# Layer 1's input rows stored as bf16 and transposed by the loads of each pass, in place of transposes on TensorE

### What is the reference?

```python
def mixer(h, pos, conv_buf, R0, w_in, conv_w, conv_b, ln_w, ln_b, w_pw, gn_w, w_out, log_g):
    z = h @ w_in                                  # [B, T, 7168]
    a, a_gate, g_conv, q, k, v, g_ret = jnp.split(z, [...], axis=-1)   # 1024 each
    u = a * jax.nn.sigmoid(a_gate)
    c, new_buf = causal_dwconv(u, conv_buf, conv_w, conv_b)            # 31 taps
    c = jax.nn.silu(layer_norm(c, ln_w, ln_b)) @ w_pw
    y_conv = jax.nn.silu(g_conv) * c
    o, R = retention(rotary(q), rotary(k) * 128 ** -0.5, v, R0, log_g) # 8 heads, chunks of 64
    o = group_norm(o) * gn_w
    y = jnp.concatenate([y_conv, jax.nn.silu(g_ret) * o], axis=-1) @ w_out
    return y, new_buf, R

def trunk(x, ...):                                # D_MODEL = 2048, DEPTH = 2
    for l in range(DEPTH):
        h = rms_norm(x, norm_pre[l])
        y, buf, R = mixer(h, ...)
        x = x + rms_norm(y, norm_post[l])
```

### What was edited?

In pass 4 of layer 0 the scaling on VectorE also multiplies by the norm's weight, laid out as a row on every partition (`wpre`, loaded once), and its bf16 rows are stored to `h1r`, one store of 128 rows a piece. The transposes on TensorE (`tr4`), the copies out of PSUM (`h4`) and the stores of transposed tiles (`h_store4`) are gone. Each load of a tile of layer 1's input in passes 1, 2 and 3 is a transposing transfer of 384 rows of `h1r`. The loads of tiles 0 and 1 for pass 1 are issued in tiles 2 and 3 of pass 4. The bf16 row buffers are two where they were three, and `ccT` is loaded to another place. Layer 0's input is made as before.

```diff
@@ -88,6 +88,8 @@
 O_TB = X0 + 24576
 O_HTM = X0 + 65536
 O_JK = X_U32
+O_WP = O_HTM + 8192
+X_CC = O_WP + 8192
 
 
 WSEQ = ([(0, i, 4 + i) for i in range(8)] + [(0, 16 + i, i) for i in range(4)] +
@@ -201,6 +208,7 @@
     pvec = din("pvec", [2, 128, NPV])
     cwv = din("cwv", [2, 128, 8 * NG * NA * 2])
     wpost = din("wpost", [2, 128, D])
+    wpre = din("wpre", [128, D])
     ccT = din("ccT", [2, 128, 2 * 8 * HS])
     sret = din("sret", [2, 2, H, HD, HD])
     ktab = din("ktab", [128, NK])
@@ -209,7 +217,8 @@
     cbf = din("cbf", [128, 144])
     wb = dint("wb", [2, NSLAB, 128, SLABW], BF16)
     x1 = dint("x1", [NTOK, D], F32)
-    hTd = dint("hTd", [2, NTILE, 128, 16 * NT], BF16)
+    hTd = dint("hTd", [NTILE, 128, 16 * NT], BF16)
+    h1r = dint("h1r", [NTOK, D], BF16)
     ud0 = dint("ud0", [2, 4, 2, 128, 2 * UW0], BF16)
     udn = dint("udn", [2, 4, NTILE, 2, 128, 2 * UW], BF16)
     acd = dint("acd", [2, NTILE, 128, 8 * NT], BF16)
@@ -360,7 +371,8 @@
         ymf = [v16(O_Y + 12288 * i, 16 * NT) for i in range(2)]
         ymv = [x.rearrange("p (m t) -> p m t", m=16) for x in ymf]
         tb = [v32(O_TB + 8192 * i, D) for i in range(5)]
-        hm4 = [v16(O_HTM + 4096 * i, D) for i in range(3)]
+        hm4 = [v16(O_HTM + 4096 * i, D) for i in range(2)]
+        wprb = v32(O_WP, D)
         jk4 = [v16(O_JK + 1024 * i, 512) for i in range(2)]
         xb4 = [v32(8192 * i, D) for i in (10, 8, 9)]
         wpb = v32(8192 * 11, D)
@@ -403,18 +415,6 @@
                     kc = 8 * half + k
                     r = e.transpose(tv[:, k * 128:(k + 1) * 128], hm0[j % 2][:, kc * 128:(kc + 1) * 128], ident)
                 r.then_inc(p_tr0, 1)
-
-            def tr4(n, s, half):
-                x = 2 * (3 * n + s) + half
-                e.wait_ge(v_hm4, 3 * n + s + 1)
-                if x > 1:
-                    e.wait_ge(v_h4, x - 1)
-                tv = bank[6 + x % 2][:].bitcast(BF16)
-                r = None
-                for k in range(8):
-                    kc = 8 * half + k
-                    r = e.transpose(tv[:, k * 128:(k + 1) * 128], hm4[s][:, kc * 128:(kc + 1) * 128], ident)
-                r.then_inc(p_tr4, 1)
 
             def conv(l, n, cb):
                 u = tix(l, n)
...
@@ -747,8 +737,6 @@
                             r = e.matmul(bank[g % 6][:], lhsT=ymv[z][:, kc, s * 128:(s + 1) * 128],
                                          rhs=sl[kc // 8][:, kc % 8, :], start=(kc == 0), stop=(kc == 15))
                         r.then_inc(p_g4, 1)
-                        if l == 0:
-                            tails4(g)
 
             e.wait_ge(d_cb, 16)
             for s in range(NSUB):
@@ -815,17 +803,6 @@
                     e.wait_ge(p_g1, 16 * (n - 1))
                     e.wait_ge(d_hs[n % 2], hs_val(n - 2))
                 h_from(0, 6 + half, s, half, n % 2).then_inc(v_h0, 1)
-
-            def h4(n, s, half):
-                x = 2 * (3 * n + s) + half
-                h = hidx(0, 4, n)
-                e.wait_ge(p_tr4, x + 1)
-                if s == 0 and half == 0:
-                    if n < 2:
-                        e.wait_ge(p_g3, 16 * (NTILE - 2 + n) + 16)
-                    else:
-                        e.wait_ge(d_hs[h % 2], hs_val(h - 2))
-                h_from(1, 6 + x % 2, s, half, h % 2).then_inc(v_h4, 1)
 
             def conv_hist(l):
                 for p in range(4):
@@ -1170,14 +1147,12 @@
                 j = 3 * n + s
                 e.wait_ge(a_x4, j + 1)
                 r = rms(st[:, A_SS + s:A_SS + s + 1], s)
-                e.tensor_scalar(out=hm4[s], in0=tb[tbi(n, s)], scalar1=r, scalar2=None,
-                                op0=ALU.mult).then_inc(v_hm4, 1)
+                if j == 0:
+                    e.wait_ge(d_wpre, 16)
+                e.scalar_tensor_tensor(out=hm4[j % 2], in0=tb[tbi(n, s)], scalar=r, in1=wprb, op0=ALU.mult,
+                                       op1=ALU.mult).then_inc(v_hm4, 1)
 
             def tails4(g):
-                for n, s in due4(0, g - 6):
-                    h4(n, s, 1)
-                for n, s in due4(0, g - 5):
-                    h4(n, s, 0)
                 for n, s in due4(0, g - 1):
                     resid(0, n, s)
                 for n, s in due4(0, g - 3):
@@ -1261,6 +1236,10 @@
                 P = pv[l]
                 b = 4 + cb % 2
                 e.wait_ge(p_cv, 8 * u + cb + 1)
+                if u == NTILE and cb == 0:
+
+                    for i in range(2):
+                        e.wait_ge(d_h1[i], h1_val(NTILE - 1, i))
                 if u > 0:
                     e.wait_ge(a_si, 8 * (u - 1) + cb + 1)
                 if cb < 2:
@@ -1507,23 +1486,22 @@
 
             def x4_stat(n, s):
                 j = 3 * n + s
-                if n > 0:
-                    e.wait_ge(p_tr4, 2 * (j - 3) + 2)
-                e.activation(out=hm4[s], in_=tb[tbi(n, s)], func=AF.Square,
+                if j > 1:
+                    e.wait_ge(d_h1[j % 2], 16 * (j // 2))
+                e.activation(out=hm4[j % 2], in_=tb[tbi(n, s)], func=AF.Square,
                              accum_out=st[:, A_SS + s:A_SS + s + 1]).then_inc(a_x4, 1)
 
-            def h_store4(n):
-                h = hidx(0, 4, n)
-                e.wait_ge(v_h4, 6 * n + 6)
-                e.dma_start(out=hTd[1, n], in_=hTf[h % 2]).then_inc(d_hs[h % 2], 16)
+            def h_rows(n, s):
+                j = 3 * n + s
+                e.wait_ge(v_hm4, j + 1)
+                e.dma_start(out=h1r[128 * j:128 * j + 128, :], in_=hm4[j % 2]).then_inc(d_h1[j % 2], 16)
 
             def tails4(g):
+                for n, s in due4(0, g - 4):
+                    h_rows(n, s)
                 for n, s in due4(0, g - 2):
                     rows_out(0, n, s)
                     x4_stat(n, s)
-                for n, s in due4(0, g - 7):
-                    if s == NSUB - 1:
-                        h_store4(n)
 
             def pass4(l):
                 if l == 0:
@@ -1663,7 +1641,11 @@
 
                 h = hidx(l, ph, n)
                 z = h % 2
-                e.dma_start(out=hTf[z], in_=hTd[l, n]).then_inc(d_hl[z], 16)
+                if l == 0:
+                    e.dma_start(out=hTf[z], in_=hTd[n]).then_inc(d_hl[z], 16)
+                else:
+
+                    e.dma_start_transpose(out=hTb[z], in_=h1r[n * NT:(n + 1) * NT, :]).then_inc(d_hl[z], 16)
 
             def u_out(l, n, p):
                 u = tix(l, n)
@@ -1720,14 +1702,13 @@
                                     e.wait_ge(d_hs[(n - 1) % 2], hs_val(n - 1))
                                     e.wait_ge(d_hs[0], hs_val(NTILE - 1) if n % 2 == 0 else hs_val(n - 1))
                                 h_load(l, 2, 0)
-                            elif l == 1:
-                                if n > 0:
-                                    e.wait_ge(p_g1, 16 * u)
-                                else:
-                                    e.wait_ge(d_hs[hidx(0, 4, NTILE - 1) % 2], hs_val(hidx(0, 4, NTILE - 1)))
+                            elif l == 1 and n > 0:
+                                e.wait_ge(p_g1, 16 * u)
+                                for i in range(2):
+                                    e.wait_ge(d_h1[i], h1_val(n + 1, i))
                                 h_load(l, 1, n + 1)
                         if l == 1 and n == 0 and gi == 10:
-                            e.wait_ge(p_tr4, 6 * NTILE)
+                            e.wait_ge(v_hm4, 3 * NTILE)
                             e.dma_start(out=cwt, in_=cwv[1]).then_inc(d_cw, 16)
                     if T.tails:
                         nc_store(l, n)
@@ -1840,15 +1821,22 @@
                         e.wait_ge(p_g4, 12 * u)
                     if not T.last:
                         ym_load(l, n + 1)
-                    elif l == 0:
-                        e.wait_ge(d_hs[0], hs_val(hidx(0, 4, n - 1)))
-                        h_load(1, 1, 0)
-                        e.dma_start(out=v32(X_AC, 2 * 8 * HS), in_=ccT[1]).then_inc(d_cc, 16)
+                    if l == 0 and n == 0:
+                        e.wait_ge(v_yr, 8 * NTILE)
+                        e.dma_start(out=wprb, in_=wpre).then_inc(d_wpre, 16)
+                    if l == 0 and n in (2, 3):
+
+                        e.wait_ge(p_g3, 16 * NTILE)
+                        for i in range(2):
+                            e.wait_ge(d_h1[i], h1_val(n - 2, i))
+                        h_load(1, 1, n - 2)
+                    if l == 0 and T.last:
+                        e.dma_start(out=v32(X_CC, 2 * 8 * HS), in_=ccT[1]).then_inc(d_cc, 16)
 
             for l in range(2):
                 e.dma_start(out=pv[l][:], in_=pvec[l]).then_inc(d_pv, 16)
             e.dma_start(out=cwt, in_=cwv[0]).then_inc(d_cw, 16)
-            e.dma_start(out=v32(X_AC, 2 * 8 * HS), in_=ccT[0]).then_inc(d_cc, 16)
+            e.dma_start(out=v32(X_CC, 2 * 8 * HS), in_=ccT[0]).then_inc(d_cc, 16)
             e.dma_start(out=kt[:], in_=ktab).then_inc(d_kt, 16)
```

(27 more changed lines are left out.)

### What did one profiled run look like?

One profiled execution on the slowest core, in us unless ns is written; L12 is line 12 of the kernel. 1 busy time (PEld: TensorE's weight loads), 2 busy tenths in 40 slices (PEclk: granted clock), 3 DMA queues, 4 the chain that ended last, 5 costly groups with the idle time before them and its releaser, 6 DMA issues.

```text
span 4922.0 us, 99215 instructions; the slowest of 8 cores (4896.8 to 4922.0 us)
## 1 busy us (share of the span) xinstructions
PE 4789.1 (97%) x34994; PEld 2781.2 (57%) x35212; DVE 2593.3 (53%) x6993; ACT 1645.0 (33%) x4699; POOL 75.8 (2%) x149
## 2 busy tenths in 40 slices
PE   5999999999999999999989999999999999999999
PEld 3566655556665666544446666556666666664444
DVE  4677766666671111377755545666667511113444
ACT  1454544444441111133324444444444311111121
POOL 0000000000000000000000000000000000000000
PEclk8999999999999999999999999999999999999999
DMA  9787854445545455555586445311111432327554
GB/s 214 188 207 211 217 180 99 104 91 101 104 156 139 118 145 127 203 214 210 203 270 168 126 146 154 113 40 41 45 45 41 168 109 84 96 66 247 189 189 154
DMA packets 185733, 703.99 MB, mean 143 GB/s; under 512 B 68256, under 2 KB 113184, under 8 KB 139296
## 3 DMA queue, kind: packets, MB, share of 16 engines
q1 hardware_dynamic: 143968, 338.96, 22.9%
q0 software_dynamic: 14352, 151.04, 14.2%
q10 hardware_dynamic: 26928, 207.63, 12.2%
HBM read 581.32 MB, written 267.26 MB: 172 GB/s over the span
## 4 chain that ended last, share of the span: by engine, by line
PE 82%; DVE 7%; issue 5%; DMA 3%; ACT 2%; SPq 0%; DVEq 0%; ACTq 0%; POOLq 0%
PE bk L389 49%; PE bk L747 12%; PE bk L510 9%; PE bk L716 5%; PE bk L448 2%; DMA arena<-wall 1%; PE bk L563 1%; DVE arena L1201 1%; DVE arena L926 1%; PE bk L586 1%; PE bk L527 1%; PE bk L588 1%; DMA udn<-arena 1%; PE bk L602 1%; PE bk L546 1%
## 5 line engine op out<-in xcount | busy, mean ns | idle before, releaser
L389 PE MATMUL bk<-arena 128*128 128x384 bf16 x16896 | 2825.2, 327 | 18.8 <-DMA arena<-hTd 13.8
L389 PEld LDWEIGHTS bk<-arena 128*128 128x128 bf16 x16896 | 1642.8, 98 | 1115.3 <-issue 46.2
L747 PE MATMUL bk<-arena 128*128 128x512 bf16 x4132 | 913.6, 379 | 4.8
L747 PEld LDWEIGHTS bk<-arena 128*128 128x128 bf16 x4224 | 411.2, 98 | 485.3 <-issue 2.2
L510 PE MATMUL bk<-arena 128*128 128x512 bf16 (+1 forms) x2050 | 464.1, 379 | 7.1 <-issue 0.6
L1152 DVE TENSOR_TENSOR arena<-bk,arena 128x384 bf16<-128x384 f32 x176 | 98.1, 557 | 573.1 <-PE bk L716 573.1
L1544 ACT ACTIVATE arena<-bk 128x512 bf16<-128x512 f32 x264 | 157.0, 595 | 725.7 <-DVE arena L1201 722.9
L510 PEld LDWEIGHTS bk<-arena 128*128 128x128 bf16 (+1 forms) x2176 | 208.6, 99 | 226.8 <-issue 2.3
L1201 DVE TENSOR_TENSOR arena<-bk,arena 128x512 f32<-128x512 f32 x264 | 178.7, 686 | 243.1 <-PE bk L747 243.1
L1141 DVE SCALAR_TENSOR_TENSOR arena<-arena,pv 128x384 bf16<-128x384 bf16 x176 | 107.9, 618 | 333.1 <-ACT arena L1472 330.3
L1472 ACT ACTIVATE arena<-bk 128x384 bf16<-128x384 f32 x168 | 82.5, 492 | 562.2 <-PE bk L389 551.1
(11 more groups left out here) (92 smaller groups left out, 3904.2 us busy)
## 6 DMA issues: line engine op xcount, KB each, us to landing
arena<-hTd SPq DMA_DIRECT2D x55, 1536.0 KB, 8.1
wb<-wall POOLq DMA_DIRECT2D x68, 1024.0 KB, 10.3
arena<-wb POOLq DMA_DIRECT2D x68, 1024.0 KB, 9.7
arena<-xin ACTq DMA_DIRECT2D x66, 1024.0 KB, 8.5
arena<-udn SPq DMA_DIRECT2D x320, 207.8 KB, 4.5
hTd<-arena ACTq DMA_DIRECT2D x22, 1536.0 KB, 11.7
ymd<-arena SPq DMA_DIRECT2D x44, 768.0 KB, 4.2
arena<-ymd SPq DMA_DIRECT2D x22, 1536.0 KB, 9.7
```

The costliest lines, as they stand in the source:

```text
L389: r = e.matmul(bank[b][:, :NT], lhsT=wv[:, kc, cc * 128:(cc + 1) * 128], rhs=hTb[hb][:, kc, :], start=(kc == 0), stop=(kc == 15))
L747: r = e.matmul(bank[g % 6][:], lhsT=ymv[z][:, kc, s * 128:(s + 1) * 128], rhs=sl[kc // 8][:, kc % 8, :], start=(kc == 0), stop=(kc == 15))
```

### How fast was the old version?

| | |
|---|---|
| timed, median | 5852.74 us |
| profiled execution, own time | 4923.71 us |
| its span, slowest core | 4922.0 us |
| spans of the 8 cores | 4896.8 to 4922.0 us |
| granted TensorE clock, mean | 0.993 to 0.996 |
| busy: TensorE matmul, weight load | 97%, 57% |
| busy: VectorE, ScalarE, GpSimd | 53%, 33%, 2% |
| DMA, mean over the span | 143 GB/s |
| chain that ended last | TensorE 82%, VectorE 7%, issue 5%, DMA 3%, ScalarE 2% |

### What was expected?

TensorE was taken to bound the kernel before and after; 33 + 18.5 - 3 = 48.5 us of the profiled 4923.71, 58 us scaled to timed runs, estimated at 50, gave 5802 us, range 5760 to 5870.

### Did it help?

The kernel now needs 1.1% more time.

The changed kernel is slower by 1.1%: ratio 1.0106, 95% interval 1.0085 to 1.0127. The profiled execution after took 4973.19 us where the one of before took 4923.71.

What follows compares the result with a forecast made beforehand.

Steps and rivals of the forecast that it cites:

- Removed transposes give 33 us, all on the path: Pass 4 of layer 0: two blocks of eight transposes cost TensorE 1.0 us a piece; 33 pieces give 33 us back.
- VectorE's longer scaling is off the path: Pass 4 of layer 0: with the copies out of PSUM gone, the longer scaling on VectorE costs no time.
- TensorE bounds it: Pass 4 of layer 0: TensorE's chain is matmul after matmul with transposes between, bounding the kernel before and after.
- A load four times as slow stays hidden: Passes 1 and 3: plain load 8.1 us, tile 48.4 or 52.0 us; four times slower stays hidden, also for what queues behind.
- The strongest way to the other side: Transposing load about 60 us: 12 us more for 11 tiles of pass 1, 8 of pass 3; near 6050 us.
- The wait at the start of layer 1 gives 18.5 us: TensorE's waits there for the tile load and VectorE's copies nearly all go: 17 us waiting, 1.5 us slow clock.
- ScalarE gives back 3 us in the last tile: Last tile of pass 4: ScalarE must wait for a store of rows before the third piece, a loss of 3 us.

### Why was the prediction wrong?

The prediction was 1% faster, a sum of 48.5 us of the profiled 4924. The kernel became 1.1% slower. Two things made the difference, each shown by a run: the expected gain turned into a new wait, and four transposing loads beside bulk traffic stalled ScalarE, the convolution and the weights; these four loads are the measured loss.

**Removed transposes give 33 us, all on the path: wrong, they gave none.** The 528 transposes took 1.0 us of TensorE's time for each of 33 pieces, and that number was right. With every transposing load replaced by a plain one the kernel took 0.9995 of the time before, and TensorE waited 32 us in pass 4, 1.2 us at each of 25 pieces, for ScalarE to release a PSUM bank. The step that failed stood in one clause, that VectorE's longer scaling is off the path. It is on it: VectorE and ScalarE hand each other every piece in a round of 15.19 us, and TensorE's matmuls for a piece take 13.97. Scaling and weighting in one step takes 2.35 us where the scaling alone took 1.28. With the weight left out of that step and all loads plain, the round fell to 14.12 us, pass 4 fell from 492.4 to 461.7 us and the kernel to 0.9936 of the time before. So in pass 4 the forecast gain of 33 us was there to 30.7 us, and the longer scaling took it away.

The trace of before already showed it. Layer 0's pass 4 had hardly any idle time on TensorE, and this was read as "TensorE bounds it". But its VectorE and ScalarE went round by themselves in 14.80 us (median, from one squaring of a finished row to the next, on every core), close to the 14.9 us a piece of TensorE, 491.8 / 33. In 420 us of that pass on core 6 VectorE waited once for TensorE, and for ScalarE every round (us in all, times, longest):

```profile
DVE st L793 <- ACT arena L1512: 43.2, 28, 1.8
DVE arena L1201 <- PE bk L747: 0.5, 1, 0.5
```

Two limits lay within 1% of each other, and taking away one leaves the other. Layer 1's pass 4, whose gapless chain served as the model, has no scaling and no squaring of the finished row. The sum of the round is this: without VectorE's two copies of 1.22 us a piece, and with the short scaling, it is 14.12 us, so the copies gone give 0.68 us, and the longer scaling takes 1.07. The copies give less than their 2.4 us because one of them filled time in which VectorE waits for ScalarE anyway: over 13 rounds it waited 20.0 us for the squaring before the change and 34.7 us with all loads plain, 1.1 us a round more.

By the Trainium skill, VectorE: DVE Perf Modes, the perf-mode tier table, a `tensor_scalar` of fp32 in SBUF runs in a double mode and a `tensor_tensor`, with two source tensors, in the single one. This trace agrees: the scaling with the weight, which reads two source tensors, took 2.35 us for 2048 columns, and the scaling alone, with one, 1.28 or 1.29 us.

**A load four times as slow stays hidden: wrong in what it counted.** The prediction compared the load's time with a tile's, 48.4 us, and took what queues behind it for hidden too. No wait of TensorE for such a load stands in the waits of any core; what wasn't hidden is what the loads do to others. Of the four transposing loads of 1.5 MB beside bulk traffic, three took 48 to 83 us to land on the slowest core (the fourth, in pass 2's first tile, 13.9 there and up to 24 elsewhere), and ScalarE's transfers beside the two in pass 4 took 21 to 56 us (medians) in place of 4 to 9. In pass 4 that stopped ScalarE, which waits for its store of rows, and thereby the release of PSUM banks: with two plain loads there, pass 4 fell from 513.0 to 492.0 us. At the end of pass 1 one such load held SyncE's queue for 38.19 us, behind which the small transfers of the convolution stand, and three weight loads of 1 MB beside it took 33.2 us to land (10.9 with a plain load there): with the loads of tiles 0 and 1 for pass 2 plain as well, the stretch up to pass 2 fell from 565.4 to 551.2 us and pass 2 from 757.8 to 752.3. With these four loads of 33 plain, the kernel took 1.0011 of the time before, where the change takes 1.0106. So nearly the whole measured loss is these four loads. The 29 others, on quiet stretches, add at most little (1.0011 against 0.9995 with all plain, intervals that overlap). The strongest way to the other side had named a slow load, but as a steady 60 us at every tile, and its 6050 us was far off.

**The wait at the start of layer 1 gives 18.5 us: mis-sized.** The wait for the load did go, but its 13.8 us were those of the slowest core; the seven others waited 5.2 to 8.8 us, so the term was read too large. In its place TensorE waits twice, 8.05 and 5.43 us on the slowest core and 14.0 us together as a mean, for VectorE, which has three pieces of pass 4 left, each with its longer scaling. With all loads plain the stretch from pass 4 to pass 2 takes 549.3 us, 547.2 before: nothing is gained. The wait for the DMA had covered a backlog of VectorE and ScalarE.

**ScalarE gives back 3 us in the last tile: too small.** It waited 15.75 us there for the store that frees one of two row buffers. VectorE waited 5.10 us for it, and TensorE's second wait of 5.43 us follows from that. The first comes from VectorE's steps: with the shorter scaling it was 5.9 us in place of 8.1, while the second stayed (7.2 to 9.2 us), and the stretch was 548.2 us, hardly shorter.

**What stays open** is why a transposing load is slow for its neighbours as well. The records say only this: its 1.5 MB are 6144 packets of 256 B. Their mean time is 23 ns in a quiet stretch of pass 2, and 191 ns beside ScalarE's transfers, which are packets of 8192 B of about 309 ns (median); the median of the small ones is 18 ns in both. So some of the small packets wait long. The Trainium skill, DMA: Bandwidth & Descriptors, section Queues, rings and completion order, says that a DMA engine goes round its queues packet by packet; by this rule a queue of small packets gets far fewer bytes a turn, and the trace agrees in so far as the transposing load slows; whether the packets of the records are those of the rule is not shown. It doesn't explain the neighbours: in the 70 us from 2150 the core moved 146 GB/s where the kernel with plain loads moved 228. The same skill, Advanced Engine Details and Errata, X-Bar Transpose (TRN2), says that "TRN2 transpose DMAs are as fast as regular DMAs". Alone this is near (a median of 11.2 us to landing against 8.1 for the plain load of before); beside bulk traffic the trace says otherwise, 82.8 us against 14.3 for a plain copy issued in pass 4 too (core 7). Nor was a third row buffer tried, as the kernel had before: it might have let ScalarE go on while a store is slow.

### What carries over to other kernels?

When a bottleneck engine is relieved, time the round of the engines that feed it and free its buffers before crediting the gain: idle time of near zero on one engine doesn't say that the next limit is far, and here it was within 1%. A step that grows by 1.07 us on an engine that is half idle can cost nearly all of it, here 0.93 us a piece, if another engine waits for it in the same round. A transposing load belongs in a stretch where its queue and the others are quiet; next to bulk loads and stores it has to be judged by what the others wait for, not by its own deadline.

### What did the runs show of the hardware that was not expected?

A transposing load from DRAM of 384 rows by 2048 bf16 occupies SyncE's queue for 5.8 to 15.6 us on quiet stretches, where a plain load's issue mostly takes 0.3 to 0.4 us, and for 21 to 73 us in pass 4 and at the end of pass 1, beside bulk traffic. While it is in flight beside such traffic, plain transfers of 0.5 to 1 MB on ScalarE's queue took 21 to 56 us (medians on core 7) instead of 4 to 9.
